# A two-layer hybrid transformer kernel: expert weight splits on a written-out schedule, permuted PSUM banks, routing counts in single-pass products, contiguous row splits

### Which function is being tuned?

```python
def grouped_moe(x, router_w, router_bias, w_gate_up, w_down):
    t = x.reshape(-1, D)                                  # 256 x 1024
    scores = jax.nn.sigmoid((t @ router_w).astype(jnp.float32))     # 16 experts
    biased = scores + router_bias.astype(jnp.float32)
    grp = biased.reshape(T, N_GROUPS, EXPERTS_PER_GROUP)  # 4 groups of 4
    grp_score = jnp.sum(lax.top_k(grp, TOP_K)[0], -1)
    sel_group = jnp.argmax(grp_score, -1)                 # one group per token
    ...                                                   # gates: top 2 experts of the group, normalised
    h = jnp.einsum('td,edf->tef', t, w_gate_up)           # 16 x 1024 x 512
    a = jax.nn.silu(h[..., :D_EXPERT]) * h[..., D_EXPERT:] * gates[..., None].astype(h.dtype)
    y = jnp.einsum('tef,efd->td', a, w_down)              # 16 x 256 x 1024
    return y.reshape(B, S, D)

for l in range(DEPTH):                                    # DEPTH = 2
    ...                                                   # x @ w_in, three mixers, w_out
    x = layer_norm(DEEPNORM_ALPHA * x + mix, ln1_g[l], ln1_b[l])
    ffn = grouped_moe(x, router_w, router_bias, exp_w_gate_up[l], exp_w_down[l])
    x = layer_norm(DEEPNORM_ALPHA * x + ffn, ln2_g[l], ln2_b[l])
```

### What does the change do?

The lists of split blocks that ScalarE and VectorE work through between units are written out as a table (`split_schedule`): blocks split ahead of the gate of unit n (front) and behind it (behind). The down block of expert 0 of rank 0 is split behind gate 0 in place of gate 1, those of experts 1 and 2 behind gates 2 and 5 in place of 4 and 7, and A of the first expert of rank 1 ahead of gate 10, before the last down block of rank 0. The loads follow the same order. The banks are renamed: 4, 5, 6, 7 become 6, 7, 5, 4 in the mixers, and the expert jobs get banks 4 to 6 for y2, y3 and gate-up 0, so that the transposes at the start of the next layer (banks 0 to 3) meet other jobs ahead of them. The counts of the groups are four fp32r products in place of six fp32 ones, the constant of the tie rule is added by VectorE, and the order of the groups is worked out behind the selection matrices. The experts' ranks inside a group (`beaten_by(bi, ...)`) move behind the gather's low parts. Feature row k*128+p instead of p*8+k is on partition p: the splits of the rows read contiguous features, and the gate-up loads read 2 KB rows in place of 8 KB ones. The fillers ahead of the gather go from 13 to 11.

```diff
 LAYER_JOBS = [
     ("xT0", 0), ("xT1", 1), ("xT2", 2), ("xT3", 3),
-    ("lat0", 4), ("lat1", 5), ("lat2", 6),
+    ("lat0", 6), ("lat1", 7), ("lat2", 5),
...
-    ("ga0", 2), ("ga1", 3), ("ga2", 4), ("ga3", 6), ("ga4", 7), ("ga5", 2), ("ga6", 3), ("ga7", 4),
-    ("gb0", 6), ("gb1", 7), ("gb2", 2), ("gb3", 3), ("gb4", 4), ("gb5", 6), ("gb6", 7), ("gb7", 2),
-    ("selT0", 0), ("selT1", 1), ("selT2", 5),
-    ("gu0", 0), ("gu1", 1), ("hT", 2), ("sc", 3), ("sa0", 4), ("sa1", 5), ("sb0", 6), ("sb1", 7),
-    ("y0", 6), ("y1", 7), ("y2", 3), ("y3", 0),
+    ("ga0", 2), ("ga1", 3), ("ga2", 5), ("ga3", 6), ("ga4", 1), ("ga5", 2), ("ga6", 3), ("ga7", 5),
+    ("gb0", 6), ("gb1", 1), ("gb2", 2), ("gb3", 3), ("gb4", 5), ("gb5", 6), ("gb6", 1), ("gb7", 2),
+    ("selT0", 7), ("selT1", 0), ("selT2", 4),
+    ("gu0", 4), ("gu1", 0), ("hT", 1), ("sc", 5), ("sa0", 2), ("sa1", 3), ("sb0", 6), ("sb1", 7),
+    ("y0", 6), ("y1", 7), ("y2", 5), ("y3", 4),
 ]
...
+def split_schedule():
+    front, behind = {n: [] for n in range(-1, N_UNIT)}, {n: [] for n in range(N_UNIT)}
+    front[-1], behind[0] = [("A", 0, 0), ("B", 0, 0)], [("D", 0, 0)]
+    for j in range(1, PER_GRP):
+        front[3 * j - 1] = [("A", 0, j), ("B", 0, j)]
+        if j < PER_GRP - 1:
+            behind[3 * j - 1] = [("D", 0, j)]
+    one = 3 * PER_GRP
+    front[one - 2], behind[one - 2], front[one - 1] = [("A", 1, 0)], [("D", 0, PER_GRP - 1)], [("B", 1, 0)]
+    for n in range(one, N_UNIT - 1):
+        front[n] = [(kind, *STEPS[n + 1][1:]) for kind in "AB"]
+        if n > one:
+            behind[n] = [("D", *STEPS[n - 1][1:])]
+    front[N_UNIT - 1] = [("D", *STEPS[n][1:]) for n in (N_UNIT - 2, N_UNIT - 1)]
+    return front, behind
+
+SPLIT_FRONT, SPLIT_BEHIND = split_schedule()
...
-        X1H, X1L = over("X1H", "AC", 0, [P, T, KD, P]), over("X1L", "AC", UNIT, [P, T, KD, P])
+        X1H, X1L = over("X1H", "AC", 0, [P, T, D]), over("X1L", "AC", UNIT, [P, T, D])
...
-                        src = a["exp_w_gate_up"][bass.ds(l, 1), e].rearrange("o e (p k) n -> p (o e k) n", k=KD)[:, rows, :]
+                        src = a["exp_w_gate_up"][bass.ds(l, 1), e].rearrange("o e (k p) n -> p (o e k) n", k=KD)[:, rows, :]
...
-                    nc.scalar.copy(X1H[:, t, :, :], feature_blocks(t)).then_inc(rows_high, 1)
+                    nc.scalar.copy(X1H[:, t, :], X[:, t, :]).then_inc(rows_high, 1)
...
                 for n in range(N_UNIT):
-                    for key in new_blocks(n + 1, "AB"):
+                    for key in SPLIT_FRONT[n]:
                         high_block(*key)
-                    if n + 1 == N_UNIT:
-                        high_block("D", *STEPS[n - 1][1:])
-                        high_block("D", *STEPS[n][1:])
                     gate_of(n)
+                    for key in SPLIT_BEHIND[n]:
+                        high_block(*key)
                     if n >= 1:
-                        if n + 1 < N_UNIT:
-                            for key in new_blocks(n - 1, "D"):
-                                high_block(*key)
                         hidden_high(n - 1)
...
-                product(ranks[:, 0:N_GRP], [(before, first_tile)])
-                product(ranks[:, N_GRP:2 * N_GRP], [(ones, first_tile), (before, second_tile)])
-                product(ranks[:, 2 * N_GRP:3 * N_GRP], [(ones, first_tile), (ones, second_tile), (ident, tb("lower_first"))]
-                        ).then_inc(*made("rank"))
-                keep_warm("ga0", l, 13)
+                both = ranks[:, N_GRP:3 * N_GRP].rearrange("p (a b) -> p a b", a=2)
+                nc.tensor.matmul(ranks[:, 0:N_GRP], before_r[:, :], first_tile, start=True, stop=True)
+                nc.tensor.matmul(both, ones_r[:, :], spread(first_tile, 1, [P, 2, N_GRP]), start=True, stop=False)
+                nc.tensor.matmul(ranks[:, N_GRP:2 * N_GRP], before_r[:, :], second_tile, start=False, stop=False)
+                nc.tensor.matmul(ranks[:, 2 * N_GRP:3 * N_GRP], ones_r[:, :], second_tile, start=False, stop=True).then_inc(*made("rank"))
+                keep_warm("ga0", l, 11)
...
-                beaten_by(bi, 8, c1, c2, esel)
                 dve.wait_ge(gsel_ready, l + 1)
                 dve.wait_ge(*full("rank", l))
                 ranks = bank("rank")[:, 0:2 * N_GRP].rearrange("p (t g) -> p t g", t=T)
-                link(v.tensor_copy(sizes, bank("rank")[:, 2 * N_GRP:3 * N_GRP]))
+                link(v.tensor_tensor(sizes, bank("rank")[:, 2 * N_GRP:3 * N_GRP], tb("lower_first"), ALU.add))
...
-                link(v.tensor_tensor(has_rank, spread(group_rank, 1, [P, N_GRP, N_GRP]), rank_no, ALU.is_equal))
-                link(v.tensor_tensor(has_rank, has_rank, group_no, ALU.mult))
-                link(v.tensor_reduce(group_at, has_rank, AX.X, ALU.add))
-                v.tensor_copy(ranked_group[0:1, :], group_at[0:1, :]).then_inc(order_ready, 1)
...
                     v.tensor_scalar(SEL[:, t, :], column, token_at[:, t:t + 1], None, ALU.is_equal).then_inc(sel_made, 1)
+                for r in range(N_GRP):
+                    ins = v.scalar_tensor_tensor(has_rank[:, r, :], group_rank, float(r), tb("group_no"), ALU.is_equal, ALU.mult,
+                                                 accum_out=group_at[:, r:r + 1])
+                link(ins)
+                v.tensor_copy(ranked_group[0:1, :], group_at[0:1, :]).then_inc(order_ready, 1)
...
                                     ).then_inc(*took(f"ga{k}"))
+                beaten_by(bi, 8, c1, c2, esel)
                 link(v.scalar_tensor_tensor(esel, esel, 1.5, spread(gsel, 2, [P, 8, 4]), ALU.is_lt, ALU.mult))
```

More of the change, by code:

```diff
@@ L45 @@
     ("xT0", 0), ("xT1", 1), ("xT2", 2), ("xT3", 3),
-    ("lat0", 4), ("lat1", 5), ("lat2", 6),
-    ("swa_v", 2), ("ret_q", 7), ("ret_k", 0), ("lat_ssq", 1),
-    ("swa_q01", 3), ("swa_q2k", 2), ("ret_vg0", 7), ("ret_vg1", 0),
+    ("lat0", 6), ("lat1", 7), ("lat2", 5),
+    ("swa_v", 2), ("ret_q", 4), ("ret_k", 0), ("lat_ssq", 1),
+    ("swa_q01", 3), ("swa_q2k", 2), ("ret_vg0", 4), ("ret_vg1", 0),
     ("ret_q_swap", 1), ("ret_k_swap", 3), ("mla_kr", 2),
[1 row of a table removed]
[1 row of a table added]
     ("mla_q0", 2), ("mla_q1", 1), ("mla_q2", 3),
[5 rows of a table removed]
[5 rows of a table added]
     ("mix0", 0), ("mix1", 1), ("mix2", 2), ("mix3", 3),
[3 rows of a table removed]
[3 rows of a table added]
     ("router", 0), ("rank", 1),
-    ("ga0", 2), ("ga1", 3), ("ga2", 4), ("ga3", 6), ("ga4", 7), ("ga5", 2), ("ga6", 3), ("ga7", 4),
-    ("gb0", 6), ("gb1", 7), ("gb2", 2), ("gb3", 3), ("gb4", 4), ("gb5", 6), ("gb6", 7), ("gb7", 2),
-    ("selT0", 0), ("selT1", 1), ("selT2", 5),
-    ("gu0", 0), ("gu1", 1), ("hT", 2), ("sc", 3), ("sa0", 4), ("sa1", 5), ("sb0", 6), ("sb1", 7),
-    ("y0", 6), ("y1", 7), ("y2", 3), ("y3", 0),
+    ("ga0", 2), ("ga1", 3), ("ga2", 5), ("ga3", 6), ("ga4", 1), ("ga5", 2), ("ga6", 3), ("ga7", 5),
[3 more added lines that the diff above has]
+    ("y0", 6), ("y1", 7), ("y2", 5), ("y3", 4),
 ]
@@ L108 @@
 FIRST_BLOCK = FIRST_SPLIT = 2
-def expert_blocks():
[L117 to L121, removed]
-    return {key: FIRST_BLOCK + i for i, key in enumerate(order)}
[L125 to L131, removed]
+def split_schedule():
[14 more added lines that the diff above has]
+SPLIT_FRONT, SPLIT_BEHIND = split_schedule()
+def expert_blocks():
+    order = list(SPLIT_FRONT[-1])
+    for n in range(N_UNIT):
+        order += SPLIT_FRONT[n]
+        j = (n + 1) // 3
+        if n == 3 * PER_GRP - 1:
+            order += [("D", SMALL_RANK, PER_GRP - 1)]
+        last = n + 1 == 3 * (PER_GRP - 1)
+        order += [] if last else SPLIT_BEHIND[n]
+        if n == 0 or n < 3 * PER_GRP - 1 and n % 3 == 2:
+            order += [("D", SMALL_RANK, j - 1)] if j else []
+            order += [("A", SMALL_RANK, j), ("B", SMALL_RANK, j)]
+    assert len(set(order)) == len(order) == 3 * N_EXP, len(order)
+    return {key: FIRST_BLOCK + i for i, key in enumerate(order)}
 BLOCK_AT = expert_blocks()
@@ L234, in tables @@
         "place": np.broadcast_to(np.arange(float(P)), (P, P)),
-        "rank_no": np.broadcast_to(np.repeat(group, N_GRP), (P, N_GRP * N_GRP)),
-        "group_no": np.broadcast_to(np.tile(group, N_GRP), (P, N_GRP * N_GRP)),
+        "group_no": np.broadcast_to(group, (P, N_GRP)),
         "lower_first": np.broadcast_to(-group / 8.0, (P, N_GRP)),
@@ L415, in build @@
         g1, g2 = ar.take(2, 4, 4), ar.take(2, 4, 4)
-        gsel, esel, gden, gates = ar.take(8), ar.take(8, 4), ar.take(2), ar.take(2, N_EXP)
+        esel, gden = ar.take(8, 4), ar.take(2)
         gov, sg = ar.take(T, PER_GRP), ar.take(N_SLOT, PER_GRP)
@@ L419, in build @@
         sizes, has_rank, group_at = ar.take(N_GRP), ar.take(N_GRP, N_GRP), ar.take(N_GRP)
-        place_of, token_at = ar.take(T, N_GRP), ar.take(T)
+        place_of, token_at, gbeat = ar.take(T, N_GRP), ar.take(T), ar.take(T, N_GRP)
         n1g, n2g = ar.take(KD), ar.take(KD)
@@ L430, in build @@
```

(48 more changed lines are left out.)

### What did one profiled run look like?

How to read it: one execution, slowest core, us unless ns; L and a number is a source line. 1 busy time by engine, 2 the same in 40 slices (tenths; PEclk the granted TensorE clock), 3 DMA queues, 4 the chain that set the end, 5 groups by cost and what they waited for, 6 DMA issues and landing times.

```text
span 1023.0 us, 14323 instructions
## 1 busy us (share of the span) xinstructions
PE 989.4 (97%) x5884; PEld 818.3 (80%) x5884; DVE 548.6 (54%) x728; ACT 444.6 (43%) x627; POOL 92.0 (9%) x75
## 2 busy tenths in 40 slices
PE   8999999999999999999999999999999999999998
PEld 8997659777778799975697776787999668999997
DVE  2105647533499351164574336995658637456544
ACT  3354314522487234343343226773478424343431
POOL 0380000000000024640000000000003100000000
PEclk9999998999999999999989999999999999999999
DMA  9910404767798548022067668984123524554531
GB/s 271 293 52 1 165 1 165 281 274 303 282 361 349 134 133 227 1 71 107 16 241 276 275 263 310 375 342 165 60 106 124 207 82 174 207 194 164 194 134 41
DMA packets 88824, 189.74 MB, mean 185 GB/s; under 512 B 24865, under 2 KB 55729, under 8 KB 80449
## 3 DMA queue, kind: packets, MB, share of 16 engines
q1 hardware_dynamic: 86976, 184.23, 49.7%
q0 software_dynamic: 1504, 2.73, 1.1%
q10 hardware_dynamic: 288, 1.99, 0.5%
HBM read 187.90 MB, written 1.05 MB: 185 GB/s over the span
## 4 chain that ended last, share of the span: by engine, by line
PE 84%; DVE 7%; ACT 3%; SPq 3%; DMA 1%; POOL 1%; issue 1%; DVEq 0%; ACTq 0%
PE bank L1167 70%; PE bank L1208 2%; PE bank L1535 2%; DVE BL L1937 2%; PE bank L1565 1%; DMA WE<-in_w_in 1%; SPq L599 1%; ACT BH L852 1%; POOL QL L702 1%; PE bank L1256 1%; DVE X L1789 1%; DVE small L1781 1%; DVE X L1793 1%; PE bank L1549 1%; DVE X L1779 1%
## 5 line engine op out<-in xcount | busy, mean ns | idle before, releaser
L1937 DVE TENSOR_TENSOR BL<-WE,BH 128x2048 fp32r<-128x2048 f32 x72 | 163.3, 2287 | 25.9 <-ACT BH L852 25.5
L852 ACT CAST BH<-WE 128x2048 fp32r<-128x2048 f32 x72 | 136.4, 1910 | 24.5 <-PE bank L1167 23.9
L1167 PE MATMUL bank<-BH,XSB 128*128 128x512 f32 x256 | 82.3, 391 | 3.3 <-DVE BL L1937 3.3
L1167 PE MATMUL bank<-BH,XSA 128*128 128x512 f32 x256 | 81.9, 391 | 2.8 <-DVE BL L1937 2.8
L702 POOL TENSOR_TENSOR QL<-WE,QH 128x2048 fp32r<-128x2048 f32 (+2 forms) x12 | 49.2, 4120 | 352.0 <-ACT QH L844 352.0
L1167 PE MATMUL bank<-WB,XT 128*128 128x512 f32 x160 | 70.4, 595 | 3.2 <-ACT XT L919 1.3
L1167 PE MATMUL bank<-XTH,WH 128*128 128x256 f32 x256 | 72.6, 284 | 0.8 <-DVE XTL L2096 0.8
L1167 PE MATMUL bank<-XTH,WL 128*128 128x256 f32 x256 | 72.4, 283 | 0.0
L1167 PE MATMUL bank<-XTL,WH 128*128 128x256 f32 x256 | 72.4, 283 | 0.0
L2034 DVE SCALAR_TENSOR_TENSOR XT<-XT,small,bank 128x256 f32<-128x256 f32 (+1 forms) x40 | 18.0, 451 | 91.2 <-ACT XT L966 91.1
L966 ACT ACTIVATE XT<-bank 128x256 f32<-128x256 f32 (+1 forms) x40 | 14.5, 364 | 119.9 <-PE bank L1167 119.9
(11 more groups left out here) (350 smaller groups left out, 2405.2 us busy)
## 6 DMA issues: line engine op xcount, KB each, us to landing
WE<-in_exp_w_gate_up SPq DMA_DIRECT2D x64, 1024.0 KB, 9.3
WE<-in_exp_w_down SPq DMA_DIRECT2D x32, 1024.0 KB, 9.7
WE<-in_w_up SPq DMA_DIRECT2D x16, 1024.0 KB, 5.3
WE<-in_w_down SPq DMA_DIRECT2D x16, 1024.0 KB, 6.0
WE<-in_w_in SPq DMA_DIRECT2D x7, 2048.0 KB, 8.5
WE<-in_w_in SPq DMA_DIRECT2D x8, 1024.0 KB, 8.2
WB<-in_w_out SPq DMA_DIRECT2D x2, 2560.0 KB, 9.8
WE<-in_w_in SPq DMA_DIRECT2D x12, 256.0 KB, 7.6
```

The source lines that it names most:

```text
L852: nc.scalar.copy(BH[pair_of(b)][:, :], raw[b % N_RAW]).then_inc(blk_high[pair_of(b)], 1)
L1167: ins = nc.tensor.matmul(dst, lhsT, rhs, start=first and n == 0, stop=last and n == len(pairs) - 1)
L1937: v.tensor_tensor(BL[pair_of(b)][:, :], raw[b % N_RAW], BH[pair_of(b)][:, :].bitcast(F32), ALU.subtract).then_inc(blk_low[pair_of(b)], 1)
```

### How fast was the old version?

| what | value |
|---|---|
| time, median of 3 runs | 1022.92 us (1022.58 to 1024.99) |
| profiled execution: time, span | 1025.02 us, 1023.0 us |
| mean granted TensorE clock | 0.992 of full speed |
| TensorE busy | 989.4 us (97%) |
| VectorE, ScalarE busy | 548.6 us (54%), 444.6 us (43%) |
| chain of waits: TensorE, VectorE, ScalarE, SyncE's queue | 84%, 7%, 3%, 3% |
| low split of expert blocks, VectorE (L1937) | 72 of 2287 ns |
| high split of expert blocks, ScalarE (L852) | 72 of 1910 ns |
| DMA | 189.74 MB, mean 185 GB/s |
| expert gate-up loads, 1 MB each | 64, median 9.3 us from issue to landing |

### What did the forecast say?

The prediction took TensorE to bound the kernel (busy 97% of the span). Its terms, 3.4 + 2.2 + 3.4 + 2.1 - 1.1, summed to 10.0 us faster, so 1013 us, range 1008 to 1018 us.

### Did it help?

Faster: a run takes 0.56% less time than it did.

The changed kernel takes 1018.48 us (median of five; 1014.6 to 1019.56) against 1023.31 us before, a ratio of 0.9944 with a 95% interval of 0.9922 to 0.9966. It is 4.8 us faster by the medians and 5.7 us by the ratio; the forecast was 10 us faster, 1013 us, and the measured median lies 0.5 us above the range of 1008 to 1018. The profiled execution took 1018.48 us, with a span of 1016.7 us.

A forecast was written before the change was run, and what follows sets the result against it.

The forecast's parts named there:

- Routing: Routing, once per layer: four single-pass count products save 1.0 us, VectorE's moved group-order operations 0.7 us; two layers 3.4 us.
- First down block split a unit earlier: Expert stage: splitting this block earlier removes TensorE's wait, in two pieces, for the low part of the hidden rows; 2.2 us.
- The wait for a low weight block: Expert stage, once per layer: 1.7 us wait for a late-freed split buffer goes with the new order; 3.4 us.
- The new wait of unit 0 behind the selection bank: First gate-up bank follows the third selection bank; twelve products end about 0.5 us later; minus 1.1 us in two layers.
- Seam: Between layers: transposes no longer wait 2.2 us for VectorE to read the last layer norm bank; 2.1 us.
- The first expert block late: Start of the expert stage: its load, starting later against the gather, may arrive late and lose part of the gain.
- Slower rows as the way to end slower: Expert stage: 2 KB gate-up rows slow the weight loads until it waits for them, about 1030 us; slower 0.03.

### Why was the prediction right in direction and nearly twice too large?

The kernel became 4.8 us faster by the medians (1023.31 to 1018.48 us) and 5.7 us by the ratio (0.9944; 0.9922 to 0.9966), where 10.0 us were forecast as the sum of five terms. The gain comes from the routing (3.2 us in two layers), the seam between the layers (3.6 us) and the earlier split of the first down block (2.3 us). Two things kept it from the forecast. In the two layers 4.0 us were given back at the start of the expert units, 2.8 us of them because TensorE ran its first seven or so long products at half clock behind an idle stretch. And one wait that was to go, 1.7 us per layer, came back as one of 1.6 us with another cause.

- **Routing, forecast 3.4 us: right.** From the last transposes to the gather it takes 12.75 us in place of 14.36. By the traces the count products make 0.9 us of it (1.26 us to 0.34), two fillers fewer 0.45 us (3.01 us to 2.56), and the wait behind them 0.3 us. The last two are VectorE's 0.7 us: the sum did not say that the fillers had to be cut from 13 to 11 for it to count. The gather now starts 0.07 us behind the last filler, so the fillers set this stage and not VectorE's chain any more. That the freed VectorE time of the contiguous row splits would not count held too: with those splits undone the gather also starts 0.07 us behind the last filler.
- **First down block split a unit earlier, forecast 2.2 us: right.** TensorE's wait of 1.1 us per layer for the low part of the hidden rows is gone.
- **The wait for a low weight block, forecast to go, 3.4 us: wrong.** The step read the wait from the split buffer alone and took the new order of the blocks to be free of others. The split buffer's wait did go, but the same order put the last down block of the smallest group into the raw buffer (one of the six that loads land in) that A, the first weight block of unit 15, takes next. That buffer is free only when the last small unit's down product has run, at 284.57 us in layer 0; the load (5.67 us), the high split (1.92) and the low split (2.30) behind it end 1.6 us after TensorE has nothing else to do. With that block loaded two places later the wait was gone, the stage was 2.1 and 1.9 us shorter in the two layers, and the kernel took 1012.7 us (in its trace 1.6 us of that are the routing's clock in layer 1). About 0.7 us of the 1.6 is the slower load: with 8 KB rows it landed in 4.92 us and the wait was 0.9 us. Where the block was loaded later, the slower load cost TensorE nothing there.
- **The new wait of unit 0 behind the selection bank, forecast -1.1 us: the wait was sized right, the clock behind it was left out, and it came to -4.0 us.** The stage from the gather to unit 2 became 2.1 and 1.9 us longer. In the run with 8 KB rows the wait was just as long, 1.5 us, but the clock stayed full, and the stage took 25.5 us: 0.6 us per layer more than the 24.89 us before the change, where the forecast had 0.55. Fillers in the idle stretch, with the bank left as it is, also brought it to 25.5 us. So 1.3 to 1.5 us per layer are the clock behind the idle stretch. Another bank for the selection took the wait away and gave 25.5 us as well, not 24.9: there the second weight block of unit 0 is ready only 16.81 us behind the gather (16.28 before the change). That delay is put down to the experts' ranks, which VectorE now works out behind the gather's low parts, ahead of the gates: TensorE waits 0.4 us for the gates there. That reading rests on the trace alone; putting the ranks back wasn't tried. Both limits end at 25.5 us here, so by these rows the 0.6 us come back only if both go; that wasn't tried either.
- **Seam, forecast 2.1 us: right in its cause, too small.** It won 3.6 us: the wait of 2.2 us went, and the 42 filler instructions behind it took 4.69 us in place of 6.23, since the clock no longer fell behind TensorE's idle stretch. With the last output bank put back, the trace had both the wait and the slow fillers again, 29.35 us in place of 25.76; the time of that kernel (1020.4 us, ratio 0.9939) shows no loss, so 3.6 us is the worth of the seam in these traces and not shown for the median.
- **The first expert block late: did not happen.** ScalarE began to split it at 175.35 us in layer 0, straight behind its own copies, and did not wait for the load.
- **Slower rows as the way to end slower: too strong.** The gate-up loads took 10.4 us from issue to landing in place of 9.3 (median), but they reach TensorE only in the one place above. The Trainium skill's page "DMA: Bandwidth & Descriptors" (Specifications) has transfers at line rate from 512 B on. The traces agree nearly: with the transfer engines busy throughout, ahead of unit 0 and in it, 399 to 409 GB/s with 2 KB rows and 426 to 432 with 8 KB rows.

The terms as they came out, 3.2 (routing) + 2.3 (first down block) - 0.2 (the weight-block wait, which costs a little more than the one it replaced) + 3.6 (seam) - 4.0 (unit 0), make 4.9 us. With the two corrections (another bank for the selection and the later small block) the kernel took 1011.5 us, ratio 0.9884 (0.9852 to 0.9916), near to what had been forecast for the change itself. That agreement is in part luck: the seam's trace won 1.5 us of clock that the forecast did not count.

### What carries over to other kernels?

When a load order changes, follow every buffer of the new order to its next user: a buffer is free when the slowest reader ahead of it is done, and the load and the splits behind it (here 9.9 us) have to fit under the work that is left. Price an idle stretch of TensorE by the clock behind it as well as by its length: here the clock behind 1.5 us idle cost nothing in two traced layers and 1.3 to 2.9 us in six, and fillers won that back while the bank stayed as it was. A wait that is removed is worth its row only if the next thing to end is looked up as well.

### What did the runs show of the hardware?

- The granted clock fell from 1.00 to 0.50 (2.4 to 1.2 GHz) behind an idle stretch of 1.51 us in the changed kernel, and not behind one of 1.50 us in the kernel with 8 KB rows. Of the eight traced layers with that stretch it fell in six, where 48 products of 512 columns took 12.5 to 14.1 us, and held in the two with 8 KB rows, where they took 11.2 us. It held in both layers with fillers in the stretch, and in all four of the two kernels with another bank for the selection, where the idle time is broken up by products. In the routing the kernel with the later small block spent 12.75 us in one layer and 11.12 us in the other, by how long the clock stayed low. The Trainium skill's page "TensorE: Matmul & The Clock Gate" (What's actually happening) knows only these two levels and says that where the change falls varies from run to run. The traces show it even within one execution: the same code took these two times in two layers. Which of the two levels a given idle stretch brings was not to be read from them.
- Runs of one kernel spread by up to 10 us (1021.74 to 1031.89, the kernel before on a second chip) at equal code, so stages of a trace settle here what a handful of times does not.
